# A hybrid decoder layer: the output projection as three products of rounded parts, with its weights in column halves

### What is the reference?

```python
def hybrid_layer(x, ...):                      # x: (1, 256, 1024)
    proj = rmsnorm(x, ln1_g) @ w_in            # q, k, v of two mixers, forget logits, branch gates
...
    gate = jax.nn.sigmoid((g_logit + b_gate).astype(jnp.float32)).astype(x.dtype)
    merged = gate[..., :D] * (o_a @ w_branch_a) + gate[..., D:] * (o_b @ w_branch_b)
    x = x + merged @ w_out                     # w_out: 1024 x 1024
    x = x + routed_ffn(rmsnorm(x, ln2_g), ...) # softmax over top 4 of 32 experts
    return x

# each expert: w_gate_up 1024 x 2048, w_down 1024 x 1024, fp32
        gu = xb @ w_gate_up[e] + b_gate_up[e]
...
        mid = (u + 1) * (g * jax.nn.sigmoid(SWIGLU_ALPHA * g))
        return mid @ w_down[e] + b_down[e]
```

### What was edited?

The output projection becomes a sum of three products, as in the input projection: rounded value by rounded weight, rounded value by the weight's remainder, and the value's remainder by rounded weight. ScalarE makes the rounded parts (`round_out`, `round_m`) and VectorE the remainders (`rest_of_out`, `rest_of_m`) among the gate multiplications. The weights come as two halves of 512 columns instead of two of 512 rows, each with a second slot for its rounded part: slots 2 and 3, and 4 and 5. Chunks 2 and 3 of the experts now go to slots 0 and 1, behind the branch projections, 4 to the gates' slot, 5 and 6 to slots 2 and 3 behind the third tile, 7 and 8 to slots 4 and 5. The merged value is stored by token tile, and the variance of the first tokens is computed ahead of a copy.

```diff
--- before.py
+++ after.py
@@ -46,9 +46,9 @@
 
 RING = 6
 EXTRA = 3
-LINE = (7, 6, 4, 5, 0, 1, 8, 2, 3)
+LINE = (7, 6, 0, 1, 8, 2, 3, 4, 5)
 SINGLES = 40
-DOUBLES = ((0, 1), (2, 3), (6, 7), (4, 5))
+DOUBLES = ((2, 3), (4, 5), (6, 7), (0, 1))
 PER = 6
 PAIR = 3
 SLOT = 4096
@@ -230,7 +230,8 @@
         qk = reg_a[:, :].rearrange("p (t d) -> p t d", t=TT)
         sq = reg_b[:, 2048:2048 + TT * BANK].rearrange("p (t d) -> p t d", t=TT)
         qkT = reg_b[:, :].rearrange("p (k s) -> p k s", k=QKW // P)
-        mT = reg_t[:, :].rearrange("p (k s) -> p k s", k=KB)
+        mT, mT_lo, mT_hi = (x[:, :].rearrange("p (t k s) -> p k t s", t=TT, k=KB) for x in (reg_t, hT_hi_f, reg_n_r))
+        WO = [NIN + 2, NIN + 3]
         junk = reg_r[:, D + BANK:2 * D]
         bgu = reg_r_r[:, 0:D]
         bgu_raw = reg_r[:, D:2 * D]
@@ -359,6 +360,7 @@
         pT_ps, pT_ok, pv, rden_ok, o_ok = (sem(n) for n in ("pT_ps", "pT_ok", "pv", "rden_ok", "o_ok"))
         oT_ps, oT_act, oT_dve, br_ps, br_mul = (sem(n) for n in ("oT_ps", "oT_act", "oT_dve", "br_ps", "br_mul"))
         mT_ok, wo_ps, x1_ok = sem("mT_ok"), sem("wo_ps"), sem("x1_ok")
+        wo_hi, wo_lo, mT_hi_ok, mT_lo_ok = (sem(n) for n in ("wo_hi", "wo_lo", "mT_hi_ok", "mT_lo_ok"))
         sq2, norm2, std2, hn_ok, x1T_ps, x1T_act, x1T_dve = (sem(n) for n in (
             "sq2", "norm2", "std2", "hn_ok", "x1T_ps", "x1T_act", "x1T_dve"))
         lg_ps, lg_ok, tops, topm, gexp2, rt, mask_ok = (sem(n) for n in (
@@ -387,7 +389,7 @@
 
             if n < NIN:
                 return 2 * (n % PAIR), 16 * (n // PAIR + 1)
-            s = n - NIN
+            s = n - NIN + (n == NIN + 3)
             return s, (0 if s % 2 else 16 * (NIN // PAIR)) + (32 if s == 0 else 16)
 
         def rounded(n):
@@ -407,6 +409,10 @@
         def chunk_of(slot, n):
             w = IN_CHUNKS[n][1]
             return slot[:, 0:KB * w].rearrange("p (k c) -> p k c", k=KB)
+
+        def chunk_by_half(slot):
+
+            return slot.rearrange("p (k c) -> p k c", k=KB)
 
         w_in = a["w_in"][0]
 
@@ -527,10 +533,9 @@
                     sp.wait_ge(rel_out, 16)
                     sp.dma_start(toep, bass.AP(scratch, 0, [[1, P], [TOEP, AH], [1, SEQ]])).then_inc(rel_in, 16)
             wbr = [(NIN, 0, a["w_branch_a"][0], 0, 2), (NIN, 2, a["w_branch_b"][0], 0, 2),
-                   (NIN + 1, 0, a["w_branch_b"][0], 2, 2), (NIN + 2, 0, a["w_out"][0], 0, 4),
-                   (NIN + 3, 0, a["w_out"][0], 4, 4)]
+                   (NIN + 1, 0, a["w_branch_b"][0], 2, 2)]
             for n, k0, w, b0, nb in wbr:
-                in_chunk_read(sp, NIN - PAIR + (n - NIN) // 2)
+                in_chunk_read(sp, NIN - PAIR)
                 sp.dma_start(ring[home(n)[0]][:, k0 * D:(k0 + nb) * D].rearrange("p (k c) -> p k c", k=nb),
                              w.rearrange("(k p) c -> p k c", p=P)[:, b0:b0 + nb, :]).then_inc(landed[home(n)[0]], 16)
 
@@ -538,18 +543,23 @@
             def single(i, halved=False):
                 load_single(sp, i // PER, i % PER, LINE[i % len(LINE)])
 
+            for half, n in enumerate(WO):
+                in_chunk_read(sp, NIN - PAIR + 1 + half)
+                sp.dma_start(chunk_by_half(ring[home(n)[0]]),
+                             a["w_out"][0].rearrange("(k p) c -> p k c", p=P)[:, :, half * BANK:(half + 1) * BANK]).then_inc(
+                                 landed[home(n)[0]], 16)
             sp.wait_ge(oT_ps, 2)
             single(0)
             single(1)
-            in_chunk_read(sp, NIN - 1)
             for t in range(TT):
                 sp.dma_start(xres[:, t, :], a["x"][0, t * P:(t + 1) * P, :]).then_inc(x2_in, 16)
+            sp.wait_ge(br_ps, KB)
             single(2)
             single(3)
-            sp.wait_ge(br_ps, KB)
+            sp.wait_ge(mT_ok, KB)
             single(4)
+            sp.wait_ge(wo_ps, 2 * TT - 1)
             single(5)
-            sp.wait_ge(mT_ok, KB)
             single(6)
             sp.wait_ge(wo_ps, 2 * TT)
             single(7)
@@ -644,7 +654,8 @@
 
             for j in range(KB):
                 pool.wait_ge(br_mul, j + 1)
-                pool.tensor_tensor(mT[:, j, :], prod[:, j % 2, 0, :], prod[:, j % 2, 1, :], ALU.add).then_inc(mT_ok, 1)
+                by_t = prod.rearrange("p i b (t s) -> p i b t s", t=TT)
+                pool.tensor_tensor(mT[:, j, :, :], by_t[:, j % 2, 0, :, :], by_t[:, j % 2, 1, :, :], ALU.add).then_inc(mT_ok, 1)
 
             pool.wait_ge(ebias_in, 80)
             pool.tensor_copy(bgu, bgu_raw).then_inc(bgu_hi, 1)
@@ -793,6 +804,25 @@
                               a["b_gate_up"][0].rearrange("e (w n c) -> e w n c", w=2, n=2)[:, :, q % 2, :]).then_inc(
                                   ebias_in, 16)
             act.dma_start(bdown[0:NE, :], a["b_down"][0]).then_inc(ebias_in, 16)
+
+            def round_out(half):
+
+                s, count = home(WO[half])
+                in_chunk_read(act, NIN - PAIR + 1 + half)
+                act.wait_ge(landed[s], count)
+                act.activation(ring_r[s + 1], ring[s], ACT.Copy).then_inc(wo_hi, 1)
+
+            def round_m(j):
+
+                act.wait_ge(mT_ok, j + 1)
+                act.activation(mT_hi[:, j, :, :], mT[:, j, :, :], ACT.Copy).then_inc(mT_hi_ok, 1)
+
+            round_out(0)
+            for j in range(3):
+                round_m(j)
+            round_out(1)
+            for j in range(3, KB):
+                round_m(j)
 
             act.wait_ge(bgu_ok, 1)
             for i in range(2 * TT):
@@ -1043,6 +1073,19 @@
             dve.wait_ge(oT_ps, 2)
             dve.tensor_copy(turned(oT[:, :, P:SEQ]), ps[1][:, 0:6 * P].rearrange("p (k s) -> p k s", k=6)).then_inc(oT_dve, 1)
 
+            def rest_of_out(half, part):
+
+                s = home(WO[half])[0]
+                cs = slice(part * SLOT // 2, (part + 1) * SLOT // 2)
+                dve.wait_ge(wo_hi, half + 1)
+                dve.tensor_tensor(ring_r[s][:, cs], ring[s][:, cs], ring_r[s + 1][:, cs], ALU.subtract).then_inc(wo_lo, 1)
+
+            def rest_of_m(js):
+
+                for j in js:
+                    dve.wait_ge(mT_hi_ok, j + 1)
+                    dve.tensor_tensor(mT_lo[:, j, :, :], mT[:, j, :, :], mT_hi[:, j, :, :], ALU.subtract).then_inc(mT_lo_ok, 1)
+
             for j in range(KB):
                 dve.wait_ge(br_ps, j + 1)
                 dve.wait_ge(gate_ok, j + 1)
@@ -1051,6 +1094,14 @@
                 dve.tensor_tensor(prod[:, j % 2, :, :], bank(4 + j % 4).rearrange("p (b s) -> p b s", b=2),
                                   gates[:, :, :].rearrange("p (b j) s -> p j b s", b=2)[:, j, :, :],
                                   ALU.mult).then_inc(br_mul, 1)
+                if j in (3, 4):
+                    rest_of_out(0, j - 3)
+                if j == 5:
+                    rest_of_m(range(0, 4))
+                if j == 6:
+                    rest_of_out(1, 0)
+            rest_of_m(range(4, KB))
+            rest_of_out(1, 1)
 
             dve.wait_ge(x2_in, 16 * TT)
             hs = [P, TOPK, NE]
@@ -1140,8 +1191,8 @@
 
             add_x1(0)
             add_x1(1)
+            variance(0)
             copy_x1(0)
-            variance(0)
             inverse(0)
             add_x1(2)
             dve.wait_ge(bgu_ok, 1)
@@ -1469,22 +1520,32 @@
                     last.then_inc(lg_ps, 1)
 
 
-            dma_done(NIN + 2)
-            dma_done(NIN + 3)
+            def out_products(i):
+
+                if i == 0:
+                    parts = ((mT_hi, 1), (mT_hi, 0), (mT_lo, 1))
+                    return [(k, x, w) for x, w in parts for k in range(KB - 1)] + [(KB - 1, x, w) for x, w in parts]
+                return [(k, x, w) for x, w in ((mT_hi, 1), (mT_lo, 1), (mT_hi, 0)) for k in range(KB)]
+
             for i in range(2 * TT):
                 t, n = i // 2, i % 2
-                for k in range(KB):
+                for at, (k, x, hi) in enumerate(out_products(i)):
+                    if i < 2 and at == 0:
+                        pe.wait_ge(wo_hi, i + 1)
+                    if i < 2 and hi == 0 and k == 0:
+                        pe.wait_ge(wo_lo, 2 * i + 2)
                     if i == 0:
-                        pe.wait_ge(mT_ok, k + 1)
-                    if i and k == KB // 2:
+                        if x is mT_lo:
+                            pe.wait_ge(mT_lo_ok, k + 1)
+                        elif hi:
+                            pe.wait_ge(mT_hi_ok, k + 1)
+                    if i and at == KB:
                         turn_x1(i - 1)
-                    if i == 2 * TT - 1 and k == KB - 1:
+                    if i == 2 * TT - 1 and at == 3 * KB - 2:
                         pe.wait_ge(lg_ok, 1)
                         route(1, range(0, KB // 2))
-                    w = ring[home(NIN + 2 + k // 4)[0]]
-                    last = pe.matmul(bank(i), mT[:, k, t * P:(t + 1) * P],
-                                     w[:, (k % 4) * D + n * BANK:(k % 4) * D + (n + 1) * BANK],
```

(3 more changed lines are left out.)

### What does the profiler show before the change?

The page is one execution under the profiler, slowest core; times in us unless marked ns, Lnnn a source line. Parts: engine busy times, 40 slices in busy tenths (PEclk is TensorE's granted clock), DMA queues, the critical chain, the costliest instruction groups (busy, mean ns, idle before and its releaser), DMA issues.

```text
span 1162.5 us, 12759 instructions
## 1 busy us (share of the span) xinstructions
PE 1079.1 (93%) x5265; PEld 518.0 (45%) x5265; DVE 240.9 (21%) x415; ACT 189.6 (16%) x352; POOL 114.6 (10%) x210
## 2 busy tenths in 40 slices
PE   8999999999999999988898889888988898889888
PEld 7888999553334334333333233333333333333332
DVE  6558652240111111000100010101000110111111
ACT  5325453230001011100110011001100110011001
POOL 3110001101010001101010101010100110010100
PEclk9999999999999999999999999999999999999999
DMA  7755336869999999999999999999999999999996
GB/s 267 267 177 197 135 145 221 344 275 374 431 426 428 427 433 431 432 429 428 430 428 431 432 433 430 431 432 428 427 433 432 432 431 432 430 427 428 431 427 276
DMA packets 40946, 440.28 MB, mean 379 GB/s; under 512 B 5216, under 2 KB 7856, under 8 KB 22224
## 3 DMA queue, kind: packets, MB, share of 16 engines
q1 hardware_dynamic: 40256, 438.87, 90.0%
q10 hardware_dynamic: 656, 0.92, 0.2%
HBM read 438.71 MB, written 1.07 MB: 378 GB/s over the span
## 4 chain that ended last, share of the span: by engine, by line
PE 58%; DMA 29%; ACT 1%; issue 1%; DVE 0%; SPq 0%; DVEq 0%
DMA reg_ab<-in_w_gate_up 26%; PE ps L1598 26%; PE ps L1623 13%; PE ps L1632 3%; PE ps L1319 3%; DMA ring<-in_w_gate_up 3%; PE ps L1556 3%; PE ps L1485 2%; PE ps L1444 2%; PE ps L1403 1%; PE ps L1570 1%; PE ps L1378 1%; ACT reg_r L846 1%; PE ps L1578 1%; PE ps L1390 1%
## 5 line engine op out<-in xcount | busy, mean ns | idle before, releaser
L1598 PE MATMUL ps<-ring,reg_ab 128*64 128x512 f32 x1440 | 320.7, 600 | 30.2 <-DMA ring<-in_w_gate_up 30.2
L1598 PEld LDWEIGHTS ps<-ring,reg_ab 128*64 128x64 f32 x1440 | 101.1, 138 | 237.2 <-issue 193.8
L1623 PE MATMUL ps<-ring,reg_r 128*64 128x512 f32 x800 | 178.9, 599 | 7.4 <-ACT reg_r L846 7.4
L1215 DVE TENSOR_SCALAR reg_r<-ps 128x512 f32<-128x512 f32 x32 | 22.1, 692 | 749.1 <-PE ps L1598 749.1
L1598 PE MATMUL ps<-reg_ab 128*64 128x512 f32 x544 | 128.7, 627 | 24.1 <-DMA reg_ab<-in_w_gate_up 24.0
L1623 PEld LDWEIGHTS ps<-ring,reg_r 128*64 128x64 f32 x800 | 66.0, 138 | 103.3 <-issue 103.2
L841 ACT ACTIVATE reg_r<-reg_r 128x512 f32<-128x512 f32 x32 | 20.2, 631 | 472.7 <-DVE reg_r L1215 472.7
L674 POOL TENSOR_TENSOR vals_r<-halves,vals 128x128 fp32r<-128x128 f32 x31 | 12.4, 402 | 764.3 <-PE ps L1564 764.3
L1598 PEld LDWEIGHTS ps<-reg_ab 128*64 128x64 f32 x544 | 39.6, 144 | 107.5 <-issue 75.2
L1304 PE MATMUL ps<-ring_r,reg_t_r 128*128 128x512 f32 (+1 forms) x256 | 58.2, 378 | 0.8 <-DVE ring_r L909 0.4
L849 ACT ACTIVATE reg_r<-ps 128x512 f32<-128x512 f32 x32 | 19.1, 598 | 224.8 <-PE ps L1623 224.8
(11 more groups left out here) (216 smaller groups left out, 878.3 us busy)
## 6 DMA issues: line engine op xcount, KB each, us to landing
ring<-in_w_gate_up SPq DMA_DIRECT2D x36, 4096.0 KB, 30.8
ring<-in_w_down SPq DMA_DIRECT2D x49, 2048.0 KB, 26.8
reg_ab<-in_w_gate_up SPq DMA_DIRECT2D x12, 4096.0 KB, 29.7
ring<-in_w_gate_up SPq DMA_DIRECT2D x18, 2048.0 KB, 14.7
reg_ab<-in_w_down SPq DMA_DIRECT2D x14, 2048.0 KB, 26.1
ring<-in_w_in SPq DMA_DIRECT2D x10, 2048.0 KB, 8.1
reg_ab<-in_w_gate_up SPq DMA_DIRECT2D x9, 2048.0 KB, 14.8
gates<-in_w_gate_up SPq DMA_DIRECT2D x4, 2048.0 KB, 16.6
```

Source lines behind the costliest of these rows:

```text
L1598: mm = pe.matmul(bank(4 + w)[n * SLOTS:(n + 1) * SLOTS, :], xT[k // 4][:, k % 4, u * SLOTS:(u + 1) * SLOTS], slot[:, at_c:at_c + BANK], st ...
L1623: last = pe.matmul(bank(6)[n * SLOTS:(n + 1) * SLOTS, :], midT[:, b, j, :], slot[:, b * D + n * BANK:b * D + (n + 1) * BANK], start=(j == ...
```

### How long did it take before?

| | |
|---|---|
| time, median of 3 runs | 1166.64 us (1165.32 to 1170.0) |
| profiled execution: its own time, its span | 1164.24 us, 1162.5 us |
| mean granted TensorE clock | 0.988 |
| TensorE busy, DMA mean | 1079.1 us (93%), 379 GB/s |
| VectorE, ScalarE, GpSimd busy | 240.9, 189.6, 114.6 us |
| branch projections L1444, start and length | 186.24, 20.96 us |
| output projection L1485, first and last start | 207.0, 238.1 us |
| first expert matmul L1598 | 247.46 us |
| load of the two parts of w_out, issue | 158.11 us |
| loads of expert chunks 0 and 1; 2 and 3; 4 and 5; 6; 7 and 8, issue | 185.13; 187.10; 207.23; 208.76; 238.70 us |

### Did it help?

Change in run time: -0.38%.

The change is slightly faster: 1161.18 us median of 11 runs (1158.24 to 1166.62) against 1165.69 us (1163.93 to 1170.0) for the kernel before. The ratio is 0.9962, with a 95% interval of 0.9948 to 0.9975, so 4.5 us, between 2.9 and 6.1 us. The profiled execution took 1161.81 us, with a span of 1160.1 us; a second profiled execution of the same kernel has a span of 1159.3 us.

The account below looks back on a forecast made before the run. The expert weight stream bounds the end, full from 290 us at 430 GB/s; before that TensorE's freeing of slots paces it. The projection saves 5.7 us, perhaps 0.3 us lost, giving 1161.2 us, range 1157.5 to 1165.5 us.

Parts of the forecast that it names:

- its sum: Output projection on TensorE: 27.5 us becomes 21.8 us, removing 5.7 us, nearly all arriving at the end, perhaps 0.3 us lost.
- The rate of the products: Output projection: 96 fp32r matmuls 0.227 us apart, 21.8 us, in place of 64 fp32 records 0.429 us apart, 27.5 us.
- A lead at the first expert reaches the end: Expert weight stream: from the tenth chunk on loads wait for TensorE, so reaching the first expert earlier moves everything as much.
- what the rounding costs: Output projection: rounding hidden, half remainders about 2 us each on idle VectorE; merged value's last block about 1 us later.
- Prefetch: Expert chunks 2 to 8 are loaded later; the last lands near 244 us, long before its use.
- the side that had the larger chance: Whole kernel: time within 0.5% of before, chance 0.48, against 0.44 for faster by over 0.5%.
- a slower kernel: Whole kernel: late merged values or rounding stall the first tiles and a stream gap opens; 1169 us, chance of slower 0.08.
- gap of some 8 us: Expert weight stream: opened by later prefetch or another clock dip, part of the slower case at 1169 us.

### Why was the prediction right, and where its sum was not?

- **Main cause.** The change makes the output projection shorter on TensorE, which the first expert waits for. 96 matmuls of values rounded to fp32r stand 0.229 us apart, 22.0 us in all, where the 64 records of the fp32 matmuls, 0.429 us apart, took 27.5 us. TensorE reaches the first expert at 244.16 instead of 247.46 us, 3.5 us earlier counted from the branch projections, and the kernel ends 4.5 us earlier (ratio 0.9962, 0.9948 to 0.9975), which agrees with 3.5 us within the interval. With all of the new loads and slots but fp32 products, the kernel took 1165.12 us against 1165.66 us before (ratio 0.9991, 0.9977 to 1.0004): the gain is not theirs.

- **The rate of the products.** One fp32 product of 512 columns is two records, 2 x 0.429 = 0.858 us, and three fp32r products are 3 x 0.229 = 0.687 us. The Trainium skill, "FP8 and Floating Point Precision", section "TensorE Precision Notes", says that true fp32 takes four passes through the array, the low part by the low part among them; the measured 0.858 / 0.229 = 3.75 is near four passes against one.

- **A lead at the first expert reaches the end.** The prediction said that from the tenth chunk on each load waits for TensorE, so the whole stream moves forward with it. That held in the traces. With one product left out of three, TensorE reached the first expert 5.4 us earlier still, the first wait for the stream ended at 509.7 us (518.9 before the change, 516.7 and 515.7 in two traces of it), and the time fell to 1155.05 us, 6.1 us lower. With the tenth chunk's load cut from 2 MB to 128 KB, which relieves the stream but not TensorE, the time stayed, at 1161.45 us. A stream that moves 418 GB/s from 228.7 to 238.7 us, where it had moved 3, is busier, but no limit there. From 290 us on it moves 430 GB/s before and after.

- **The step that was mis-sized: what the rounding costs.** The prediction called it hidden and allowed 0.3 us for losses; of 5.7 us it kept 5.4, and TensorE kept 3.5. The losses in the trace are 1.08 us of waiting for the sum with x and 0.35 us for a late block of the rounded merged value, whose addition on GpSimd took 2.7 instead of 0.73 us beside one of VectorE's remainders; the matmuls at 0.229 instead of 0.227 us are 0.2 us. By subtraction some 0.6 us are left for the changes between kinds of matmul and transposes, which no run took apart. The prediction priced VectorE's remainders by their length when alone, and did not look at what GpSimd does at the same moment. Its length was low too: 2 us is half of a mean of 3.7 us over whole and half remainders of the input projection, where a half one takes 2.28 us, but with the bias rounding out of its way VectorE was still 0.91 us ahead of TensorE. The last half remainder took 4.48 us instead of 2.28 beside GpSimd's bias rounding, and the sum with x stood behind it. With the bias rounding held back until after it, it took 2.28 us, TensorE's wait of 1.08 us was gone, and the first expert came 1.3 us earlier. In its trace the first wait for the stream ended at 513.6 us, 2.0 us earlier than in the second trace of the change. But the median of that kernel was 1162.38 us, not lower, so what the repair is worth at the end is not settled.

- **The Trainium skill on this**, "SBUF — State Buffer", section "Who interferes with whom", says that VectorE and GpSimd share one pair of ports, which one instruction holds exclusively. The trace agrees: the delay of the remainder, 4.48 - 2.28 = 2.2 us, is about GpSimd's whole instruction of 2.45 us that began 0.13 us before it. In the same way GpSimd's three additions beside VectorE's remainders, from 197.89 us on, took 6.43 us, where one alone took 0.73 us.

- **Prefetch.** The last of the first nine chunks was forecast to land near 244 us; by the trace's landing times it did at 250.4 us, since the stream first had to bring three chunks issued ahead of it from 226.8 us on. TensorE uses it near 281 us, 30 us later, so the miss cost nothing that the runs show.

- **The time.** 1161.2 us was forecast and 1161.18 us measured, and that exactness is luck, as two errors cancel: the gain was taken as 5.4 us where 4.5 was measured, from a base of 1166.64 us, the median of three runs, where that of eleven is 1165.69 us. A gain of 0.38% lies within 0.5%, the side that had the larger chance, and a slower kernel did not come about: the rounding stalled TensorE by 1.4 us, and no gap of some 8 us opened in the stream.

### What carries over to other kernels?

When a stream of loads is fed by slots that TensorE frees, shorten TensorE's path to the first consumer, and read what it is worth from that consumer's start, not from the sum of the instructions removed. When elementwise work moves to an idle VectorE, look at what GpSimd does in the same microseconds and at what stands behind it in VectorE's order. Two traces of this 1160 us kernel differed by 1.1 us in where TensorE's first wait for loads ended, so a reading of that size wants a second trace or an experiment.

### What did the runs show of the hardware?

In these traces the delay between VectorE and GpSimd falls on whichever starts second. GpSimd rounds the biases in two instructions, a cast of 1.2 us and a subtraction of 2.45 us. In the first trace of the change the subtraction began at 211.19 us, ahead of the half remainder at 211.32 us, and delayed it (4.48 us). In the second the cast began at 209.56 us and the subtraction at 210.80 us, both while VectorE was among the four small remainders of the merged value, and those took 4.99 us instead of 1.95, the half remainder behind them 2.28 us:

```profile
208.55 4.99 DVE L1087 TENSOR_TENSOR reg_t_r<-reg_t,reg_n_r 128x256 fp32r<-128x256 f32 x4
213.46 2.28 DVE L1081 TENSOR_TENSOR ring_r<-ring,ring_r 128x2048 fp32r<-128x2048 f32 x1
215.67 0.68 DVE L1114 TENSOR_TENSOR xres<-ps,xres 128x512 f32<-128x512 f32 x1
```

The sum with x began at the same moment in both, 215.7 us. The other way round, an addition of GpSimd that began at 205.96 us, behind a half remainder begun at 205.80 us, took 2.7 us, and the remainder its usual 2.27 us.

A dip of the granted clock to the lower of its two levels (1.2 GHz), 3.4 us long, begins between 259 and 269 us in six of the seven executions traced, and it delays the loads that TensorE releases behind it by about 1.5 us: the fourteenth chunk of the experts was issued at 269.7 us in the trace of the change without the dip, and at 271.2 us in the one with it.
